# A fixed slot map for the next tile's stages is replaced by generators that are drained against per-engine budgets

## The chip, the cores and the metric

The kernel runs on the eight cores of one Trainium2 chip. Every core runs the same program on its own half of one of four sequences (4096 positions, plus 128 positions ahead of them). The metric is the device time of the slowest core in microseconds: 2267.27 us, the median of the runs before (lowest 2266.68).

## The reference

```python
def reference(x, ...):                       # x: (4, 8192, 1024) float32, one layer
    y = rms_norm(h, mix_norm_g[l])
    z = y @ w_in[l] + b_in[l]                # 2048 columns: value | gate | u | v, 512 each
    out_a = silu(layer_norm(causal_dwconv31(value * sigmoid(gate))))
    out_b = gelu(u) * (tril(w_spatial) @ layer_norm(gelu(v)) + b_spatial)   # blocks of 128
    h = h + concat[out_a, out_b] @ w_out[l]
    y2 = rms_norm(h, ffn_norm_g[l])
    gate, val = split(causal_dwconv3(y2 @ w_up[l]))     # 2 x 2816 columns
    h = h + (silu(gate) * val) @ w_down[l]
    return rms_norm(h, final_norm_g)
```

## The kernel before

**Tiles and stages.** Everything is held transposed: 128 channels on the partitions, positions along the free axis. A core works through a halo of 128 positions (tile 0, which only feeds the convolutions) and eight tiles of 512 positions. For each tile there are three parts. The *mixer part* is an RMSNorm (`rms_stages`, mode "y1"), the input projection (`s_in` for units 0 to 2, `s_invv` for unit 3), the gMLP path (`s_vln`, `s_vln_d`, `s_sp`), the 31-tap convolution as 31 diagonal matmuls for each of four chunks (`s_conv`), its LayerNorm (`s_st2`, `s_lna`), the output projection (`s_out` for units 4 and 5) and a second RMSNorm (mode "y2"). The *feed-forward part* is 17 slots (`ffn_slots`, L539): 11 up units (slots 0 to 10) of two pairs each (`s_pair`, L546) and 6 down groups (`s_down`, L630; slots 11 to 16). The last part is the final RMSNorm (mode "final") and the store. An RMSNorm has four stages: `s_sq` (eight Square activations into `mx`), `s_stat` (eight matmuls with ones), `s_y` (Ln, then Exp with scale -0.5), `s_yd` (eight DVE multiplies).

**A pair.** 16 matmuls of 512 columns fill two PSUM banks. ACT reads each bank twice with Identity (`acc`, `bb`), DVE adds the shifted third tap and small corrections at the edge (`uh`, `corr`), POOL adds `bb` into `acc`. Then ACT runs Silu on the gate's `acc`, which waits for POOL, and POOL multiplies gate and value into `g`. In tile 1 a pair has a few more instructions for the halo, and its weights come by POOL's DMA queue.

**Order.** A planner (`_Prog`) appends each operation to its engine's stream as the Python program reaches it, and works out the semaphore waits from the tiles read and written. So each engine runs strictly in the order in which the program was written out. The feed-forward slots of tile ti are written in order, and the stages of the tile after it are put behind slots by a fixed list, whole stage by whole stage (the final norm of the tile before goes behind slots 0 to 2, its store behind slot 4):

```python
SLOT_MAP = [5, 6, 6, 7,                    # first norm: s_sq, s_stat, s_y, s_yd
            8, 8, 9, 9, 10, 11, 12,        # s_in(0..2), s_invv, s_vln, s_vln_d, s_sp
            12, 12, 13, 13,                # four s_conv
            13, 14, 14, 15, 15,            # s_cev, s_st2, s_lna, s_out(4), s_out(5)
            15, 16, 16, 16]                # second norm
```

So two convolutions and `s_sp` stand ahead of down group 13, two more convolutions ahead of 14, `s_st2` ahead of 15, both `s_out` ahead of 16, and the second norm's statistics and multiplies behind 16.

**Memory and queues.** Weights pass through a ring of four slots of 1 MB, one for each unit. `need(u)` makes sure that unit u is loaded and asks for the three units ahead. The first pass over the weights is loaded and cast by POOL's DMA queue and saved to DRAM scratch by SP's; later passes load the scratch by SP's queue. Loads of x (`load_x`) and stores of the output (`store_out`, L659) are issued on ACT's queue. PSUM has eight banks taken in rotation (`next_bank`); `hold=True` keeps a bank out of the rotation until `release`. Each of the two halves of the down projection holds four. The residual h lives in `xbuf`, two tiles deep; the final norm writes into `cu` and `vt`, which are also scratch of the mixer.

All engine operations come from helpers, so the profile's lines are those of the helpers: L130 activation, L134 tensor_tensor, L138 scalar_tensor_tensor, L142 tensor_scalar, L146 copy, L169 matmul, L175 DMA.

Of the kernel before, what the change touches and what calls it, by code (L numbers as in the profile page):

```python
# [15 lines left out]
HALO = 128  # L16
# [35 lines left out]
class _Prog:  # L52
# [9 lines left out]

    def op(self, eng, fn, reads=(), writes=(), sem=None, inc=1):
        deps = {}
# [100 lines left out]
def _MM(lst):  # L165
    def f(e):
        last = None
        for (o, l, r, st, sp) in lst:
            last = e.matmul(o, l, r, start=st, stop=sp)  # L169
        return last  # L170
    return f
# [9 lines left out]
def build_nc(nt=NT):  # L181
# [29 lines left out]
    with ExitStack() as es:  # L211
# [120 lines left out]

        def prefetch():
            for ent in pending[:NSLOT - 1]:
                if not ent[1]:
                    issue_load(ent[0])
                    ent[1] = True

        def need(u):
            assert pending and pending[0][0] == u, (u, pending[:3])  # L340
            prefetch()
            pending.pop(0)
            prefetch()

        def load_x(ti, c0, T):
            s = ti % 2
            P.op(_DBG.get("xq", "act"), _DMA([(xbuf[s][:, :, 0:T], xT_v[:, :, c0:c0 + T])]),
                 writes=[("x", s, k) for k in range(KD)], sem=f"xl{s}", inc=16)

# [3 lines left out]
        def rms_stages(ti, T, gcol, mode):  # L353
# [3 lines left out]

            def s_sq():
                for k in range(KD):
                    P.op("act", _ACT(out=mx[:, k, 0:T], in_=xs[:, k, 0:T], func=AF.Square),  # L360
                         reads=[("x", s, k)], writes=[("mx", k)])

            def s_stat():
                b = next_bank(hold=True)
                st["b"] = b
                P.op("pe", _MM([(psb[b][:, 0:T], onesm[:], mx[:, k, 0:T], k == 0, k == KD - 1) for k in range(KD)]),
                     reads=[("mx", k) for k in range(KD)] + ["onesm"], writes=[PS(b)])

            def s_y():
                b = st["b"]  # L370
                P.op("act", _ACT(out=st_r[:, 0:T], in_=psb[b][:, 0:T], func=AF.Ln, bias=vcol(C_EPSR), scale=1.0),
                     reads=[PS(b), "vecs"], writes=["st_r"])
                release(b)
                P.op("act", _ACT(out=st_r[:, 0:T], in_=st_r[:, 0:T], func=AF.Exp, scale=-0.5), reads=["st_r"], writes=["st_r"])

            def s_yd():
                for k in range(KD):
                    if mode == "final":
                        if k < 4:
                            dst, key = cu[:, k, 0:T], ("cu", k)  # L380
                        else:
                            dst, key = vt[:, k - 4, 0:T], ("vt", k - 4)
# [4 lines left out]
                    P.op("dve", _STT(out=dst, in0=xs[:, k, 0:T], scalar=vcol(gcol + k), in1=st_r[:, 0:T],  # L387
                                     op0=ALU.mult, op1=ALU.mult),
                         reads=[("x", s, k), "st_r", "vecs"], writes=[key])
            return [(s_sq, None), (s_stat, None), (s_y, None), (s_yd, None)]  # L390

        def mixer_stages(ti, T, is_halo):
# [6 lines left out]
            def s_in(u):  # L399
                def f():  # L400
                    slot = unit_slot[u]
                    sv = slotv(slot)
                    for ecl in range(4):
                        b = next_bank()
# [394 lines left out]
```

How the kernel before makes its waits and increments, by code:

```python
            def body(eng):  # L105
                for waits, fn, semname, inc in self.streams[engname]:
                    for sn, v in waits:
                        eng.wait_ge(sems[sn], v)
                    if fn is None:
                        continue
                    instrs = fn(eng)
                    if not inc:
                        continue
                    if not isinstance(instrs, (list, tuple)):
                        instrs = [instrs]
                    per = inc // len(instrs)
                    assert per * len(instrs) == inc
                    for ins in instrs:
                        ins.then_inc(sems[semname], per)
```

## Time and profile before

| what | value |
|---|---|
| median of the runs | 2267.27 us (2266.68 lowest) |
| the profiled execution | 2267.7 us |
| its span, first to last instruction, slowest core | 2266.1 us |
| span of the cores | 2257.6 to 2266.1 us |
| mean granted TensorE clock of the cores | 0.886 to 0.896 |
| busy share of the span: PE, ACT, DVE, POOL | 75%, 44%, 41%, 32% |
| chain that ended last: PE, DVE, ACT, POOL, issue | 36%, 23%, 20%, 9%, 9% |

The busy shares are averages over stages with different limits, and no engine is near full. The chain moves between PE, DVE, ACT and POOL, so it is read stage by stage: which wait ends last in each. In the timeline, a row's bracket is the time for which its engine sat idle before it and what ended that.

### The profile page before, as it was taken

To read this page: it belongs to the slowest core of one execution; us is meant where nothing else is said; L and a number is where in the kernel's file an instruction comes from. 1 tells how busy PE (TensorE), PEld (TensorE's weight loads), DVE (VectorE), ACT (ScalarE), POOL (GpSimd) and SP (SyncE) were. 2 spreads that over 40 slices of the span, in tenths; PEclk is the share of its full clock that TensorE was granted. 3 is DMA by queue.
4 is the path that set the end of the run, shared out by engine and by line. 5 is a ranking of instruction groups with operands and counts; after the bars stand their busy time and mean duration, and the time that the engine had idled before them with its cause. 6 is when DMAs were issued, how large, how long until landed. Compare 5 with 4: busy or idle time off the path is not lost.

```text
span 2266.1 us, 24357 instructions; the slowest of 8 cores (2257.6 to 2266.1 us)
## 1 busy us (share of the span) xinstructions
PE 1691.6 (75%) x7940; PEld 764.7 (34%) x7940; DVE 936.4 (41%) x2044; ACT 1005.3 (44%) x1606; POOL 732.4 (32%) x590
## 2 busy tenths in 40 slices
PE   2467667886588775897578875987768975787876
PEld 1323333432234322443234332443224432343332
DVE  3242344434443444523544344434445234443442
ACT  4322455325751366425552256514654255522671
POOL 1010575204630055202641046301552036410580
PEclk8688888999889997999889988999879998899998
DMA  9851795942431332313432233313423224322242
GB/s 198 215 112 12 113 173 112 197 129 90 152 112 56 111 137 105 130 56 112 149 112 93 93 119 123 129 54 112 151 81 126 75 97 146 113 91 93 93 149 74
DMA packets 103885, 260.35 MB, mean 115 GB/s; under 512 B 49488, under 2 KB 62672, under 8 KB 79440
## 3 DMA queue, kind: packets, MB, share of 16 engines
q1 hardware_dynamic: 28224, 201.13, 24.9%
q0 software_dynamic: 57728, 23.60, 9.4%
q10 hardware_dynamic: 17808, 34.08, 4.4%
q8 instruction: 64, 1.05, 0.2%
q14 instruction: 61, 0.50, 0.1%
HBM read 241.48 MB, written 40.89 MB: 125 GB/s over the span
## 4 chain that ended last, share of the span: by engine, by line
PE 36%; DVE 23%; ACT 20%; POOL 9%; issue 9%; DMA 2%; DVEq 1%; ACTq 1%; another core or an unknown queue 0%; POOLq 0%
PE ps L169 36%; POOL acc L134 8%; ACT acc L130 7%; DVE acc L138 6%; DVE y L138 4%; ACT bb L130 4%; ACT mx L130 3%; ACT L130 2%; DVE uh L146 2%; DMA ring<-w_in 2%; DVE vt L134 2%; DVE cu L134 2%; DVE cu L138 2%; DVE vlnz L134 1%; ACT st_r L130 1%
## 5 line engine op out<-in xcount | busy, mean ns | idle before, releaser
L169 PE MATMUL ps<-y,ring 128*128 128x512 bf16 (+1 forms) x3680 | 849.7, 394 | 279.8 <-DVE acc L138 83.6
L134 POOL TENSOR_TENSOR acc<-acc,bb 128x511 f32<-128x511 f32 x352 | 450.7, 1282 | 1172.1 <-DVE uh L146 1006.2
L169 PEld LDWEIGHTS ps<-y,ring 128*128 128x128 bf16 x3680 | 368.7, 103 | 753.5 <-issue 378.9
L130 ACT ACTIVATE acc<-ps,vecs_s 128x512 f32<-128x512 f32 x352 | 272.2, 773 | 173.2 <-PE ps L169 127.2
L169 PE MATMUL ps<-g,ring 128*128 128x512 bf16 x1408 | 314.4, 383 | 8.4 <-DVE acc L138 8.4
L138 DVE SCALAR_TENSOR_TENSOR acc<-ps,vecs_s,acc 128x510 f32<-128x510 f32 x352 | 263.4, 748 | 95.0 <-ACT bb L130 62.1
L146 DVE COPY uh<-ps 128x2 f32<-128x2 f32 x308 | 48.8, 159 | 480.1 <-ACT bb L130 479.5
L134 POOL TENSOR_TENSOR g<-acc 128x512 bf16<-128x512 f32 x176 | 226.9, 1289 | 47.5 <-ACT acc L130 25.0
L130 ACT ACTIVATE bb<-ps,vecs_s 128x512 f32<-128x512 f32 x352 | 241.9, 687 | 0.0
L130 ACT ACTIVATE acc<-acc 128x512 f32<-128x512 f32 x176 | 111.2, 632 | 286.3 <-POOL acc L134 285.9
L169 PE MATMUL ps<-a,diag 128*128 128x512 bf16 (+1 forms) x1116 | 229.8, 368 | 0.0
L130 ACT ACTIVATE cu<-ps,vecs_s 128x512 f32<-128x512 f32 (+1 forms) x108 | 65.3, 654 | 323.5 <-PE ps L169 285.5
L169 PEld LDWEIGHTS ps<-g,ring 128*128 128x128 bf16 x1408 | 138.7, 99 | 178.2 <-issue 15.2
L134 DVE TENSOR_TENSOR xb<-xb,ps 128x512 f32<-128x512 f32 (+1 forms) x136 | 86.0, 662 | 242.6 <-PE ps L169 242.6
L130 ACT ACT_TABLE_LOAD x97 | 124.5, 1283 | 133.0 <-POOL acc L134 59.4
L169 PE MATMUL ps<-mx,onesm 128*128 128x512 bf16 (+1 forms) x208 | 74.4, 527 | 144.0 <-ACT mx L130 137.6
L130 ACT ACTIVATE mx<-xb 128x512 bf16<-128x512 f32 (+1 forms) x208 | 106.3, 591 | 162.6 <-PE ps L169 130.1
L169 PE MATMUL ps<-mx,ring 128*128 128x512 bf16 (+1 forms) x576 | 126.8, 387 | 38.8 <-ACT mx L130 38.8
L169 PEld LDWEIGHTS ps<-a,diag 128*128 128x128 bf16 x1116 | 106.1, 100 | 119.2 <-issue 4.8
L138 DVE SCALAR_TENSOR_TENSOR y<-xb,vecs_s,st_r 128x512 bf16<-128x512 f32 (+1 forms) x144 | 104.6, 797 | 39.0 <-ACT st_r L130 39.0
L169 PEld LDWEIGHTS ps<-mx,ring 128*128 128x128 bf16 x576 | 57.5, 105 | 108.6 <-issue 55.3
L175 POOL DMA_DIRECT2D ring<-w_up x44 | 39.1, 906 | 169.6 <-PE ps L169 169.6
(56 smaller groups left out, 840.7 us busy)
## 6 DMA issues: line engine op xcount, KB each, us to landing
ring<-scr SPq DMA_DIRECT2D x167, 1024.0 KB, 4.8
scr<-ring SPq DMA_DIRECT2D x23, 1024.0 KB, 5.9
xb<-xT ACTq DMA_DIRECT2D x8, 2048.0 KB, 8.1
ring<-w_up POOLq DMA_DIRECT2D x44, 256.0 KB, 6.7
outT<-cu ACTq DMA_DIRECT2D x8, 1024.0 KB, 4.2
outT<-vt ACTq DMA_DIRECT2D x8, 1024.0 KB, 7.3
ring<-w_in POOLq DMA_DIRECT2D x4, 1024.0 KB, 36.9
ring<-w_down POOLq DMA_DIRECT2D x4, 1024.0 KB, 18.6
```

The costliest lines, as they stand in the source:

```text
L130: return lambda e: e.activation(**kw)
L134: return lambda e: e.tensor_tensor(**kw)
L138: return lambda e: e.scalar_tensor_tensor(**kw)
L146: return lambda e: e.tensor_copy(**kw)
L169: last = e.matmul(o, l, r, start=st, stop=sp)
L175: return lambda e: [e.dma_start(out=o, in_=i) for o, i in pairs]
```

## The change

Stages become Python generators that yield after each operation with a booked cost: 0.65 for any ACT or DVE operation, 0.225 for each matmul. A class `Drip` holds a queue of the next tile's stages. After each up pair (before: after each slot of two pairs) and after each down group, `drain` writes out operations from the queue until the budget of one engine is used up. Stages that need a ring slot may start only behind the second pair of a unit or behind a down group. Two marks stand in the queue: `vt_done` behind `s_vln_d`, `cu_done` behind `s_lna`. Ahead of slots 13 and 16 the queue is drained without a budget until such a mark is met. A barrier keeps the second norm's `s_yd` behind the last up pair. The queue of a tile begins with the load of x, the final norm of the tile before, a gap of one pair and its store, and goes on with the next tile's stages in the old order. The program is written out twice, first dry to learn the order of the units.

Besides: loads of x and stores go to SP's queue; banks used by a stage are held while it is written out; the down projection's result goes to `vt` and `cu` instead of back into `xbuf` (`hout`), and the final norm works on these in place; `need` and a new `close` keep a ring slot from being refilled while its unit is still being written out.

```diff
     def op(self, eng, fn, reads=(), writes=(), sem=None, inc=1):
+        cost = 0.65
+        if eng == "pe":
+            cost = 0.225 * getattr(fn, "nmm", 8)
+        if self.dry:
+            return (eng, cost)
+        self._op(eng, fn, reads, writes, sem, inc)
+        return (eng, cost)
...
             def s_sq():
                 for k in range(KD):
-                    P.op("act", _ACT(out=mx[:, k, 0:T], in_=xs[:, k, 0:T], func=AF.Square),
-                         reads=[("x", s, k)], writes=[("mx", k)])
+                    ap, key = src(k)
+                    yield P.op("act", _ACT(out=mx[:, k, 0:T], in_=ap, func=AF.Square), reads=[key], writes=[("mx", k)])
...
+            return [(s_in(0), 0), (s_in(1), 1), (s_in(2), 2), (s_invv, 3), (s_vln, None), (s_vln_d, None), (MARK, "vt_done"), (s_sp, None),
                     (s_conv(0), None), (s_conv(1), None), (s_conv(2), None), (s_conv(3), None),
+                    (s_cev, None), (s_st2, None), (s_lna, None), (MARK, "cu_done"), (s_out(4), 4), (s_out(5), 5)]
...
                     f0()
+                    yield 0
                     f1()
+                    yield 1
...
+        BUD_PAIR = _DBG.get("bud_pair") or {"act": 1.4, "dve": 1.4, "pe": 3.6, "sp": 9, "pool": 9}
+        BUD_DOWN = _DBG.get("bud_down") or {"act": 4.0, "dve": 5.5, "pe": 7.0, "sp": 9, "pool": 9}
...
+            def drain(self, budget, until=None, allow_units=True):
+                bud = dict(budget) if budget is not None else None
+                while self.q or self.gen is not None:
+                    if self.gen is None:
+                        head = self.q[0]
...
+                        if head[0] == MARK:
+                            self.q.pop(0)
+                            if until is not None and head[1] == until:
+                                return
+                            continue
...
+                        if head[1] is not None and not allow_units:
+                            return
+                        fn, u = self.q.pop(0)
+                        if u is not None:
+                            need(u)
+                        self.gen_unit = u
+                        self.gen = fn()
+                    try:
+                        eng, cost = next(self.gen)
+                    except StopIteration:
...
+                        continue
+                    if bud is not None:
+                        bud[eng] -= cost
+                        if bud[eng] <= 0:
+                            return
...
+                if ti > 1:
+                    _, pc0, pT, _ = tiles_sched[ti - 1]
+                    drip.add(rms_stages(ti - 1, pT, C_G3, "final"))
+                    drip.add([(GAP, 1), (store_out(ti - 1, pc0, pT), None)])
                 if ti + 1 <= NT_:
...
+                    drip.add(r1 + mixer_stages(ti + 1, nT, False) + r2[:3] + [(BARRIER,)] + r2[3:])
+                for si, (fn, u) in enumerate(slots):
+                    if si == 13:
+                        drip.drain(None, until="vt_done")
+                    if si == 16:
+                        drip.drain(None, until="cu_done")
+                    if u is not None:
+                        need(u)
+                    is_up = si < 11
+                    for part in fn():
+                        drip.tick()
+                        if si == 10 and part == 1:
+                            drip.up_done = True
+                        if (not is_up) or part == 1:
+                            close(u)
+                        drip.drain(BUD_PAIR if is_up else BUD_DOWN, allow_units=(not is_up) or part == 1)
+                drip.up_done = True
+                drip.drain(None)
```

## Rows read from the trace of the kernel before

**Rows 1.** the page's first line: span and instructions of the profiled core

```profile
span 2266.1 us, 24357 instructions; the slowest of 8 cores (2257.6 to 2266.1 us)
```

**Rows 2.** windows, tiles 1 and 4: busy us (count), PEclk, DMA share, GB/s

```profile
243.00:520.00 277.00, 221.57 (x1265) 102.19 (x1264) 117.30 (x276) 116.06 (x194) 113.87 (x100) 0.90 0.68 137
1041.50:1304.20 262.70, 204.48 (x908) 90.48 (x908) 113.04 (x240) 120.89 (x184) 84.88 (x66) 0.90 0.30 109
```

**Rows 3.** timeline, tile 4, one pair: start, us, engine, op [idle <-releaser]

```profile
1101.47 0.76 ACT L130 ACTIVATE acc<-ps,vecs_s 128x512 f32<-128x512 f32 x1
...
1105.69 0.63 ACT L130 ACTIVATE acc<-acc 128x512 f32<-128x512 f32 x1 [1.63 <-POOL acc L134]
...
1106.23 0.76 ACT L130 ACTIVATE acc<-ps,vecs_s 128x512 f32<-128x512 f32 x1
...
1107.67 0.16 DVE L146 COPY uh<-ps 128x2 f32<-128x2 f32 x1 [2.06 <-ACT bb L130]
```

**Rows 4.** timeline, tile 4: the norm's DVE blocks and what ACT waits for

```profile
1091.94 0.78 ACT L130 ACTIVATE acc<-ps,vecs_s 128x512 f32<-128x512 f32 x1 [7.18 <-DVE vt L138]
...
1147.56 7.39 DVE L138 SCALAR_TENSOR_TENSOR y<-xb,vecs_s,st_r 128x512 bf16<-128x512 f32 x8
...
1157.64 0.63 ACT L130 ACTIVATE acc<-acc 128x512 f32<-128x512 f32 x1 [6.80 <-POOL acc L134]
```

**Rows 5.** timeline of ACT, tile 4: function set changes around Silu

```profile
1070.60 0.63 ACT L130 ACTIVATE acc<-acc 128x512 f32<-128x512 f32 x1 [1.63 <-POOL acc L134]
...
1071.25 1.28 ACT L130 ACT_TABLE_LOAD   x1
...
1072.55 0.69 ACT L130 ACTIVATE st_r<-ps,vecs_s 128x512 f32<-128x512 f32 x1
...
1078.07 1.28 ACT L130 ACT_TABLE_LOAD   x1 [1.61 <-POOL acc L134]
...
1164.35 2.43 ACT L130 ACTIVATE cu<-ps,vecs_s 128x512 f32<-128x512 f32 x4
```

**Rows 6.** groups by line: ACT table loads, count, busy, mean ns, idle

```profile
L130 ACT ACT_TABLE_LOAD x97 | 124.5, 1283 | 133.0 <-POOL acc L134 59.4 <-PE ps L169 53.3 <-DMA xb<-xT 9.9
```

**Rows 7.** timeline, tile 4: the Squares of a norm and its statistics matmuls

```profile
1121.05 4.25 ACT L130 ACTIVATE mx<-xb 128x512 bf16<-128x512 f32 x8
...
1125.44 3.57 PE L169 MATMUL ps<-mx,onesm 128*128 128x512 bf16 x8 [11.75 <-ACT mx L130]
```

**Rows 8.** timeline of ACT, tile 4: first pair after the matmul block

```profile
1175.31 0.78 ACT L130 ACTIVATE acc<-ps,vecs_s 128x512 f32<-128x512 f32 x1 [8.53 <-PE ps L169]
```

**Rows 9.** timeline, tile 4 into 5: the tail, from the last Silu on

```profile
1208.55 1.28 ACT L130 ACT_TABLE_LOAD   x1
...
1219.26 3.18 PE L169 MATMUL ps<-wsm,vlnz 128*128 128x128 bf16 x32 [6.07 <-DVE vlnz L134]
...
1240.94 13.57 PE L169 MATMUL ps<-a,diag 128*128 128x512 bf16 x62
...
1255.26 1.26 ACT L130 ACTIVATE y<-ps,vecs_s 128x512 bf16<-128x512 f32 x2
...
1261.26 1.89 PE L169 MATMUL ps<-y,ones 128*128 128x512 bf16 x8
...
1273.23 15.57 PE L169 MATMUL ps<-mx,ring 128*128 128x512 bf16 x64 [3.18 <-ACT mx L130]
...
1288.90 4.27 ACT L130 ACTIVATE mx<-xb 128x512 bf16<-128x512 f32 x8 [15.93 <-PE ps L169]
...
1298.61 5.39 DVE L138 SCALAR_TENSOR_TENSOR y<-xb,vecs_s,st_r 128x512 bf16<-128x512 f32 x8 [2.03 <-ACT st_r L130]
...
1304.25 5.93 PE L169 MATMUL ps<-y,ring 128*128 128x512 bf16 x20 [8.54 <-DVE ctmp L134]
...
1309.42 0.78 ACT L130 ACTIVATE acc<-ps,vecs_s 128x512 f32<-128x512 f32 x1 [10.91 <-PE ps L169]
```

**Rows 10.** timeline of ACT at the head: the first Ln

```profile
21.06 0.37 ACT L130 ACTIVATE st_r<-ps,vecs_s 128x128 f32<-128x128 f32 x1 [8.12 <-DMA ident_s<-ident]
```

More of the change, by code:

```diff
@@ L335, in prefetch, with close @@
                 if not ent[1]:
+                    if slot_open[state["unit_seq"] % NSLOT]:
+                        return False
                     issue_load(ent[0])
                     ent[1] = True
+            return True
         def need(u):
             assert pending and pending[0][0] == u, (u, pending[:3])
+            if not pending[0][1] and slot_open[state["unit_seq"] % NSLOT]:
+                hooks["finish_current"]()
+                assert not slot_open[state["unit_seq"] % NSLOT]
             prefetch()
+            assert pending[0][1]
             pending.pop(0)
+            slot_open[unit_slot[u]] = True
+            prefetch()
+        def close(u):
+            slot_open[unit_slot[u]] = False
             prefetch()
@@ L346, in load_x, with hout @@
             s = ti % 2
-            P.op(_DBG.get("xq", "act"), _DMA([(xbuf[s][:, :, 0:T], xT_v[:, :, c0:c0 + T])]),
+            P.op("sp", _DMA([(xbuf[s][:, :, 0:T], xT_v[:, :, c0:c0 + T])]),
                  writes=[("x", s, k) for k in range(KD)], sem=f"xl{s}", inc=16)
+        MARK = "mark"
+        def hout(k, T):
+            if k < 4:
+                return vt[:, k, 0:T], ("vt", k)
+            return cu[:, k - 4, 0:T], ("cu", k - 4)
         def slotv(slot):
@@ L408, in f @@
                         if u == 0:
-                            P.op("act", _ACT(out=cu[:, ecl, 0:T], in_=psb[b][:, 0:T], func=AF.Sigmoid,
+                            yield P.op("act", _ACT(out=cu[:, ecl, 0:T], in_=psb[b][:, 0:T], func=AF.Sigmoid,
                                              bias=vcol(C_BIN + 4 + ecl), scale=1.0),
@@ L662, in f @@
                 oc = c0 - HALO
-                P.op(_DBG.get("xq", "act"), _DMA([(outT_v[:, 0:4, oc:oc + T], cu[:, :, 0:T]), (outT_v[:, 4:8, oc:oc + T], vt[:, :, 0:T])]),
-                     reads=[("cu", k) for k in range(4)] + [("vt", k) for k in range(4)], writes=[("out", ti)],
-                     sem=f"os{s}", inc=32)
+                yield P.op("sp", _DMA([(outT_v[:, 0:4, oc:oc + T], vt[:, :, 0:T]), (outT_v[:, 4:8, oc:oc + T], cu[:, :, 0:T])]),
+                           reads=[("cu", k) for k in range(4)] + [("vt", k) for k in range(4)], writes=[("out", ti)],
+                           sem=f"os{s}", inc=32)
@@ L718, in build_nc @@
-        _, lc0, lT, _ = tiles_sched[NT_]
-        plan += rms_stages(NT_, lT, C_G3, "final")
-        plan.append((store_out(NT_, lc0, lT), None))
-        for fn, u in plan:
-            if u is not None:
-                pending.append([u, False])
-        for fn, u in plan:
-            if u is not None:
-                need(u)
-            if _DBG.get('trace_stage'):
-                _DBG['trace_stage'](getattr(fn, '__qualname__', str(fn)))
-            fn()
+        GAP, BARRIER = "gap", "barrier_up"
@@ new lines, in build_nc, with need, close @@
+        unit_order = []
+        real_need = need
+        P.dry = True
+        real_close = close
+        def need(u):
+            unit_order.append(u)
+            unit_slot[u] = 0
+        def close(u):
+            pass
+        run_program()
+        P.dry = False
+        need = real_need
+        close = real_close
+        state.update({"bank": 0, "unit_seq": 0, "held": set()})
+        unit_in_scr.clear()
+        unit_slot.clear()
+        for u in unit_order:
+            pending.append([u, False])
```

243 lines of the change are left out of this document (148 added, 95 removed).

## The prediction

> **What bounds the kernel now.** First the page and the table by stage [rows 1, 2]: tiles 2 to 7 are alike, 262.7 us each (tile 1's stretch is 277, tile 8 has no next tile). In one such tile PE is busy 204.5 us, ACT 120.9, DVE 113.0, POOL 84.9. No engine is full, so the average names no bound; the timeline of one tile does, cut in two.
>
> In the **up stretch** (22 pairs of `s_pair`) ACT paces. One undisturbed pair takes 1106.23 - 1101.47 = 4.76 us of ACT [rows 3]: four Identity activations, a 1.63 us wait for POOL's add, and Silu. PE needs 16 x 13.57/62 (0.219 each, the conv row of [rows 9]) = 3.5 us for the same pair and runs ahead until PSUM is full. Whatever else ACT does or waits for is added to 4.76. From tile start (first Identity) to the 22nd Silu's end are 262.7 - 100.9 = 161.8 us, where 100.9 is 1208.53 to 1309.42 [rows 9]; 22 x 4.76 = 104.7; so 57.1 us are additions.
>
> In the **tail** (1208.53 to the next tile's first Identity) PE paces, with waits of 6.07, 3.18 and 8.54 us [rows 9]: for the gMLP LayerNorm, for the conformer LayerNorm (already covered in part by a down group that stands between), and for the RMSNorm before the next tile.
>
> **Where the additions sit.** Eight Squares cost 4.25 us [rows 7]. A block of eight DVE multiplies of 7.39 us stands in DVE's queue ahead of the next pair's DVE work, and ACT loses about 7 us for each of two such blocks [rows 4]. Sigmoid wants its block of eight matmul groups first: 8.53 us [rows 8]. And each change of function set costs a table load: Silu ends at 1071.23, the load starts at 1071.25, Ln at 1072.55, so 1.3 us a switch [rows 5]. The load back to Silu starts only after the 1.61 us wait for POOL, so that wait does not hide it [rows 5]. There are 97 loads in all [rows 6], 12 in a steady tile.
>
> **What the change emits.** The costs booked are 0.65 for an ACT or DVE op and 1.8 for eight matmuls; an up pair's budget (1.4, 1.4, 3.6) lets through three ACT ops, or three DVE ops, or two PE groups, and stops there. Counting in a steady tile (D1 is what follows pair 1):
> - D1 to D3: eight Squares of the last norm (tile before), its statistics matmuls, Ln. D4: Exp and three multiplies; D5, D6: five more; D7: store.
> - D7 to D12: the same for the next tile's first norm. D12 starts `s_in(0)`.
> - Sigmoid falls in D12, D13, D14 (1, 2, 1); `s_in(1)` in D14 to D16; Gelu in D16 to D21 (1, 2, 2, 1, 1, 1); D22: Ln, Exp and 3 of 16 DVE ops of `s_vln_d`.
> - The first down slot lets nine DVE ops through, the second the last four, and then pops the mark `vt_done` as it goes on into `s_sp`. At slot 13, `drain(None, until="vt_done")` therefore never meets that mark: it empties the queue. All of `s_sp`'s rest, four convolutions, LayerNorm, both `s_out` and the second norm stand on PE ahead of the third down group; slots 14 to 16 have nothing to interleave.
>
> **Up stretch, step by step, on ACT.**
> 1. Table loads. Ln and Exp now lie in two different drains with a Silu between: 4 loads per norm (before 2), two norms: +4. Sigmoid three excursions, Gelu six: 18 loads (before 4): +14. So 30 a tile, not 12: +18 x 1.28 = 23.0 us of ACT, all in the up stretch, all in series.
> 2. The DVE blocks go. Three multiplies of 7.39/8 = 0.92 us [rows 4] nearly fit the 2.06 us in which DVE idles in a pair [rows 3]; they and the wait for Exp make the next pair about 1.2 us late, once per norm.
> 3. A new wait: Ln directly follows its own Squares, so ACT now waits out the statistics matmuls, 3.57 us after a PE idle [rows 7] and 0.1 to return: 3.7 per norm. Before, two pairs lay between.
> 4. A norm thus costs 4.25 + 3.7 + 4 x 1.28 + 0.75 + 0.6 + 1.2 = 15.6. Before: 4.25 + 2 x 1.28 + 1.3 + about 7 = 15.1 and, with the first, DMA issues on ACT that now stand on SP. The bounds: with Ln's wait gone, 11.9; with all three multiplies late each time, 18.
> 5. D12: the first `s_in` group waits for the last two multiplies, which stand behind pair 12's DVE work (that ends 1105.6 - 1101.5 = 4.1 us after the pair began [rows 3]; two multiplies of 0.85, between 5.39/8 and 7.39/8, make it 5.8), then takes 3.57 after idle [rows 7]; the second group and half of pair 13 (1.75 each) follow, so pair 13's first Identity comes at 12.9 instead of 4.76: +8.1. D13 to D22's Silu: 3.8 + 3.2 + 1.3 + 1.9 + 3.8 + 3.8 + 3 x 3.2 + 1.3 = 28.7, each 1.28 per load and 0.6 per activation [rows 5]. Sum 36.8.
>
> New up stretch: 104.7 + 1.3 (first Silu's load) + 15.6 + 15.6 + 36.8 = 174.0, so **+12.2**. The three fine-grained gains (two DVE blocks, the PE block) are real but smaller than loads and waits.
>
> By the Trainium skill, "ScalarE: Activation LUTs", section "What ACT_TABLE_LOAD costs", a switch costs a load of about 1283 ns and a drain of about 1380 ns more. The load's length agrees with the trace, the drain does not: load and Ln follow within 0.02 us [rows 5]. The same page ("Table sets: the hidden batching unit") advises batching calls by set, which speaks against this change.
>
> **Tail, step by step, from the 22nd Silu's end** [rows 9]. `s_sp` starts as before at 10.7 (it waits for the same 16 DVE ops). Then 3.1 (`s_sp`), 27.1 (four convolutions), 2.0 (wait for the last evictions, 1254.51 to 1256.52, until now under a down group), 1.9 (`s_st2`), 10.1 (LayerNorm chain, 1263.15 to 1273.23, all of it now PE idle; before, a 7 us down group covered most), 15.6 (`s_out`), 4.6 (eight Squares, which reuse `mx` and so can't start sooner; before under a down group), 3.5 (statistics at the lower clock), 112 down matmuls at 0.219: 24.5. The second norm's Ln, Exp and multiplies (about 10 us) now run under these downs: the 8.54 us wait goes, and the first Identity follows 1.9 us after PE's start instead of 5.2. Sum 105.0 against 100.9: **+4.1**. Were the LayerNorm chain hidden, it would be -6 a tile; nothing on PE stands there to hide it.
>
> **Sum.** Steady tile +16.3, six of them (2 to 7): +98. Tile 1 has no last norm, and its mixer runs six drains earlier, so its `s_vln_d` hides under pairs; up about +10, tail about -2: +8. Tile 8 only has the last norm: 0. The x loads and stores moved to SP: nothing, bounded by +5 at the head, since the first Ln waits 8.12 us for constants anyway [rows 10]; the store waits for D6's multiplies with ring loads behind it, but these run three units ahead. Edits costed at nothing: the bank holds act while the program is written out and leave the rotation of banks as it is but for banks held over a pair (at most two of eight); a ring slot is refilled later, but at least two units ahead of its use, some 13 us against the one or two pairs (3.5 us each) that PE runs ahead. Total +106 on the profiled run's 2267.7 (1.6 more than its span; the median of the runs, 2267.27, is the same), 2373.7, taken as **2370 us**, 4.5% longer. About 2% is what a measurement of this kernel can tell from no change.
>
> **Rivals.**
> - A, not slower: the loads back to Silu run during the wait for POOL. 14 of the loads lie there, 17.9 us a steady tile, 15 in tile 1: 2370 - 123 = **2247**. It decides if the load does not inherit Silu's wait; the row with 1.61 us ahead of the load speaks against it. Chance 0.07.
> - B, the same time: PE keeps its lead, so that Ln and the first Sigmoid find their matmuls done. 7.4 + 6.2 us a steady tile, 10 in tile 1: 2370 - 92 = **2278**. For it: before, Ln never waited. Against: the Squares it needs are queued directly ahead. Chance 0.14.
> - A and B both, or a gain I don't see: 2155, faster. Chance 0.10.
> - C, still slower: a switch away from Silu or back empties ACT for as long again as the load lasts. 1.28 us more for each of 18 x 6 + 16 added loads is 159: **2529**. The 0.02 us on either side of the load [rows 5] speak against. Chance 0.06. The page named above has such a drain as a rule; by its figure the sum would be 171 more.
> - Forecast: 0.63, its own range 2335 to 2410.
>
> Chances: slower 0.63 + 0.06 = 0.69; same 0.07 + 0.14 = 0.21; faster 0.10. The range runs from A to the forecast's upper end with a little for extra waits at the lower clock: 2240 to 2420.
>
> **What would show it.** Some 220 table loads instead of 97; ACT's line with Ln waiting over 3 us for PE in the up stretch; in each steady tile, four convolutions and both `s_out` on PE with no down matmul between, a 10 us PE gap ahead of `s_out`, and no gap ahead of the next tile's first pair; steady tiles near 279 us. I am wrong if down groups still stand between the convolutions (the mark was met), if loads overlap the wait for POOL, or if pairs beside Sigmoid and Gelu take much less than 8 us.

## The result and the profile after

The changed kernel takes 2516.8 us (median), the kernel before 2267.8 in the same rounds: 1.1105 times as long, 95% interval 1.1088 to 1.1122 (in some executions of either kernel the cores of one die ran at a lower granted clock and up to 5% longer; they are left out of the ratio). The direction was forecast, the size was not: 249 us more instead of 106.

The page of the changed kernel, first line and busy times; then the row of table loads in the groups by line:

```profile
span 2515.2 us, 24350 instructions; the slowest of 8 cores (2506.0 to 2515.2 us)
PE 1730.8 (69%) x7940; PEld 772.6 (31%) x7940; DVE 955.0 (38%) x2044; ACT 1171.7 (47%) x1734; POOL 739.1 (29%) x590
L141 ACT ACT_TABLE_LOAD x225 | 288.7, 1283 | 368.6 <-POOL acc L145 185.1 <-PE ps L180 152.0 <-DMA xb<-xT 15.1
```

225 loads answer [rows 6] with its 97. No engine is near full: PE fell from 75% to 69% of the span, ACT rose from 44% to 47%. Each tile's start can be read from the write of `ctmp`. Timeline of DVE, the start of tiles 2, 3 and 8:

```profile
561.64 0.20 DVE L145 TENSOR_TENSOR ctmp<-uh,vecs_s 128x44 f32<-128x44 f32 x1
...
858.66 0.20 DVE L145 TENSOR_TENSOR ctmp<-uh,vecs_s 128x44 f32<-128x44 f32 x1
...
2343.82 0.20 DVE L145 TENSOR_TENSOR ctmp<-uh,vecs_s 128x44 f32<-128x44 f32 x1
```

The same writes in the kernel before, tiles 2 and 8 (tile 3 starts at 778.36):

```profile
515.63 0.20 DVE L134 TENSOR_TENSOR ctmp<-uh,vecs_s 128x44 f32<-128x44 f32 x1
...
2092.70 0.20 DVE L134 TENSOR_TENSOR ctmp<-uh,vecs_s 128x44 f32<-128x44 f32 x1
```

So the head and tile 1 give 46.0 us of the excess, six steady tiles 205.1 (297.0 each against 262.8: 34.2 more, where 16.3 was forecast), and tile 8 gives 2 back. Windows of one steady tile, of its up stretch and of its tail (window, length, then busy us of PE, PEld, DVE, ACT, POOL with counts, PEclk, DMA share, GB/s):

```profile
1155.84:1452.86 297.02, 211.53 (x909) 92.21 (x908) 114.22 (x241) 144.23 (x202) 85.55 (x66) 0.85 0.26 96
1156.78:1340.19 183.41, 124.85 (x521) 53.01 (x520) 75.13 (x164) 122.42 (x169) 84.28 (x65) 0.82 0.31 114
1340.19:1453.79 113.60, 86.67 (x391) 39.20 (x390) 39.10 (x76) 21.80 (x33) 1.27 (x1) 0.89 0.19 69
```

Against [rows 2] ACT is busy 23.3 us longer in a tile, 18 loads by 1.28, and the tile is 34.2 longer: even if every load were in series they would not fill it. The up stretch is 183.4 (forecast 174.0, before 161.8), the tail 113.6 (forecast 105.0, before 100.9).

**The up stretch.** PE and ACT around the last norm's statistics, then around the first Sigmoid (timeline: start, us, engine, op, in brackets the idle time before and its releaser):

```profile
1175.45 1.13 ACT L141 ACTIVATE mx<-cu 128x512 bf16<-128x512 f32 x2
1180.38 1.28 ACT L141 ACT_TABLE_LOAD   x1 [3.80 <-PE ps L180]
1181.68 0.69 ACT L141 ACTIVATE st_r<-ps,vecs_s 128x512 f32<-128x512 f32 x1
1184.13 0.78 ACT L141 ACTIVATE acc<-ps,vecs_s 128x512 f32<-128x512 f32 x1 [1.77 <-PE ps L180]
...
1176.73 3.57 PE L180 MATMUL ps<-mx,onesm 128*128 128x512 bf16 x8 [13.14 <-ACT mx L141]
1180.10 6.10 PE L180 MATMUL ps<-y,ring 128*128 128x512 bf16 x26
...
1253.46 12.72 PE L180 MATMUL ps<-y,ring 128*128 128x512 bf16 x45 [15.27 <-DVE y L149]
...
1257.16 1.28 ACT L141 ACT_TABLE_LOAD   x1 [5.58 <-PE ps L180]
...
1263.47 0.78 ACT L141 ACTIVATE acc<-ps,vecs_s 128x512 f32<-128x512 f32 x1 [4.32 <-PE ps L180]
```

PE idles 13.14 us for the Squares that have just been given to ACT. The next pair's 16 matmuls stand behind the statistics in PE's order. So ACT waits twice: 3.80 for the statistics, and 1.77 for that pair. The same happens at the first in-projection, where PE waits 15.27 for multiplies just given to DVE, and ACT 5.58 and 4.32 behind it.

The kernel before has a slot, two pairs, at each of these places: its Squares stand behind slots 0 and 5 and the statistics behind 1 and 6, the first norm's multiplies behind slot 7 and the first in-projection behind 8. So PE has the matmuls of two pairs to do before it can be held. The new queue kept the order of the stages, but not these gaps. The groups by line sum it: the statistics matmuls, changed kernel above, before below (count, busy, mean ns, idle before them):

```profile
L180 PE MATMUL ps<-mx,onesm 128*128 128x512 bf16 x192 | 80.9, 597 | 283.8 <-ACT mx L141 283.8
```

```profile
L169 PE MATMUL ps<-mx,onesm 128*128 128x512 bf16 x192 | 72.5, 546 | 128.8 <-ACT mx L130 122.4 <-ACT uh L130 6.5
```

**The tail.** Timeline of PE and DVE from the last Silu on:

```profile
1350.91 3.57 PE L180 MATMUL ps<-wsm,vlnz 128*128 128x128 bf16 x32 [5.42 <-DVE vlnz L145]
1354.28 27.26 PE L180 MATMUL ps<-a,diag 128*128 128x512 bf16 x124
1383.68 1.89 PE L180 MATMUL ps<-y,ones 128*128 128x512 bf16 x8 [2.14 <-ACT y L141]
1395.65 15.71 PE L180 MATMUL ps<-mx,ring 128*128 128x512 bf16 x64 [10.09 <-ACT mx L141]
1415.86 3.21 PE L180 MATMUL ps<-mx,onesm 128*128 128x512 bf16 x8 [4.50 <-ACT mx L141]
1418.87 5.75 PE L180 MATMUL ps<-g,ring 128*128 128x512 bf16 x24
1429.40 20.84 PE L180 MATMUL ps<-g,ring 128*128 128x512 bf16 x88 [4.79 <-DVE vt L145]
...
1421.96 5.39 DVE L149 SCALAR_TENSOR_TENSOR y<-xb,vecs_s,st_r 128x512 bf16<-128x512 f32 x8 [9.81 <-ACT st_r L141]
1427.27 2.47 DVE L145 TENSOR_TENSOR vt<-xb,ps 128x512 f32<-128x512 f32 x4
```

Four convolutions without a down matmul between, 2.14 and 10.09 us of PE idle, the Squares, and no wait ahead of the next tile: as forecast, row by row. Not forecast is 4.79: the four adds that free the down groups' banks stand on DVE behind the second norm's eight multiplies.

**Tile 1.** Timeline of POOL and PE:

```profile
400.78 7.08 POOL L187 DMA_DIRECT2D ring<-w_up  x8
...
414.14 6.28 PE L180 MATMUL ps<-y,ring 128*128 128x512 bf16 x16 [18.14 <-DMA ring<-w_up]
```

Two units' weights are asked for together at 400.78, and PE waits 18.1 us for them; with two shorter ones it waits 23.2 in this tile (5.8 to 25.6 on the eight cores). The kernel before has no such wait there, on any core.

### The profile page after: what moved, and what is told of

The parts are those of the page before. It is cut to its first block, busy times and chain, and to the rows that moved or that the text cites. A ratio compares the mean times of both kernels' runs of the same rounds, so it can differ in the third digit from the quotient of the medians.

```text
span 2515.2 us, 24350 instructions; the slowest of 8 cores (2506.0 to 2515.2 us)
## 1 busy us (share of the span) xinstructions
PE 1730.8 (69%) x7940; PEld 772.6 (31%) x7940; DVE 955.0 (38%) x2044; ACT 1171.7 (47%) x1734; POOL 739.1 (29%) x590
## 4 chain that ended last, share of the span: by engine, by line
PE 37%; ACT 24%; DVE 18%; issue 9%; POOL 8%; DMA 2%; DVEq 1%; another core or an unknown queue 0%; ACTq 0%; POOLq 0%
PE ps L180 37%; POOL acc L145 7%; ACT acc L141 7%; ACT L141 6%; DVE acc L149 6%; ACT mx L141 4%; ACT bb L141 3%; DVE y L149 3%; DVE uh L157 2%; DMA ring<-w_in 2%; DVE cu L145 2%; DVE vt L145 2%; ACT cu L141 1%; DVE vlnz L145 1%; ACT st_r L141 1%
## 5 line engine op out<-in xcount | busy, mean ns | idle before, releaser
L145 POOL TENSOR_TENSOR acc<-acc,bb 128x511 f32<-128x511 f32 x352 | 456.8, 1298 | 1383.1 <-DVE uh L157 1204.0
L141 ACT ACT_TABLE_LOAD x225 | 288.7, 1283 | 368.6 <-POOL acc L145 185.1
L180 PE MATMUL ps<-g,ring 128*128 128x512 bf16 x1408 | 336.1, 403 | 58.1 <-DVE vt L145 32.3
L180 PE MATMUL ps<-mx,onesm 128*128 128x512 bf16 (+1 forms) x208 | 82.9, 575 | 304.2 <-ACT mx L141 304.2
L180 PEld LDWEIGHTS ps<-g,ring 128*128 128x128 bf16 x1408 | 144.1, 103 | 250.6 <-issue 106.2
L180 PE MATMUL ps<-mx,ring 128*128 128x512 bf16 (+1 forms) x576 | 132.0, 398 | 88.0 <-ACT mx L141 88.0
L149 DVE SCALAR_TENSOR_TENSOR y<-xb,vecs_s,st_r 128x512 bf16<-128x512 f32 (+1 forms) x144 | 111.8, 840 | 124.0 <-ACT st_r L141 124.0
L141 ACT ACTIVATE mx<-xb 128x512 bf16<-128x512 f32 (+1 forms) x144 | 72.8, 578 | 135.3 <-PE ps L180 135.2
L180 PEld LDWEIGHTS ps<-mx,onesm 128*128 128x128 bf16 x208 | 25.3, 133 | 351.4 <-issue 348.8
L145 DVE TENSOR_TENSOR acc<-acc,corr 128x2 f32<-128x2 f32 x308 | 79.1, 257 | 32.4 <-DVE acc L149 0.5
## 6 DMA issues: line engine op xcount, KB each, us to landing
ring<-w_down POOLq DMA_DIRECT2D x4, 1024.0 KB, 17.2
```

What stands on the lines that cost most here:

```text
L141: return lambda e: e.activation(**kw)
L145: return lambda e: e.tensor_tensor(**kw)
L149: return lambda e: e.scalar_tensor_tensor(**kw)
```

## The experiments

One line a run; the span is that of the profiled execution, "tile" the mean of the six steady tiles.

| run | edit | span, us | tile, us | table loads |
|---|---|---|---|---|
| before | | 2266.1 | 262.8 | 97 |
| after | the change | 2515.2 | 297.0 | 225 |
| e1 | after, one function set | 2363.7 | 275.7 | 1 |
| e2 | before, one function set | 2181.7 | 252.6 | 1 |
| e3 | after, mark met | 2503.6 | 296.8 | 225 |
| e4 | after, a pair between Squares and statistics | 2397.6 | 280.0 | 197 |
| e5 | after, a pair between statistics and Ln | 2509.5 | 297.0 | 197 |
| e6 | after, the pair's two banks apart | 2469.2 | 290.2 | 225 |
| e7 | after, unit stages in one piece | 2569.7 | 309.7 | 139 |
| e8 | after, norm behind the third down group | 2494.4 | 293.9 | 225 |
| e9 | e4 + e6 + e8 | 2349.0 | 273.4 | 197 |
| e10 | before, Silu inside the next pair | 2130.3 | 245.6 | 97 |
| e11 | e9, Silu inside the next pair | 2227.2 | 256.2 | 197 |
| e12 | e11, and a pair ahead of the in-projection | 2134.9 | 242.2 | 179 |

**e1 and e2: what do the function sets cost?** In both kernels Sigmoid and Gelu become Silu, and Ln and Exp become Identity, so that no set changes. The values computed are then others; the operations, their sizes and their order stay.

```diff
-                yield P.op("act", _ACT(out=st_r[:, 0:T], in_=psb[b][:, 0:T], func=AF.Ln, bias=vcol(C_EPSR), scale=1.0),
+                yield P.op("act", _ACT(out=st_r[:, 0:T], in_=psb[b][:, 0:T], func=AF.Identity, bias=vcol(C_EPSR), scale=1.0),
...
-                            yield P.op("act", _ACT(out=cu[:, ecl, 0:T], in_=psb[b][:, 0:T], func=AF.Sigmoid,
+                            yield P.op("act", _ACT(out=cu[:, ecl, 0:T], in_=psb[b][:, 0:T], func=AF.Silu,
...
```

> The changed kernel with Sigmoid and Gelu replaced by Silu, Ln and Exp by Identity, so that one function set serves all of ACT (the values computed are others, the work is the same). Theory (the added function set changes cost their 1.28 us each in series on ACT): the 225 loads fall to a handful and a steady tile loses about 30 us, a little less than 30 x 1.28 = 38 since pairs 13 to 17, which carry 32 matmuls, then run at PE's 7 us: tile 297 to about 266, the whole about 2516 to 2290. Rival (loads mostly hidden behind the wait for POOL or for PE): a steady tile loses under 15 us, the whole stays above 2410.

> The kernel before with the same replacement: what function set changes cost there. Theory: 97 loads fall to a handful, a steady tile loses 10 to 14 us (12 loads, 11 of them on ACT's path), the whole about 2267 to 2180. Together with the run beside it: if all of the slowdown were loads, the two kernels would now take the same time; by the theory some 100 us of it stay, for the waits at the norms, the end of the tile and tile 1's weights.

e2's tile lost 10.2 us, as its theory had it. e1's lost 21.3, between its theory (about 30) and its rival (under 15). The sets cost the kernel before 84.4 us (2266.1 - 2181.7) and the changed one 151.5. So the 128 added loads, 164 us of ACT, are worth 67 us of time, 11 of the 34 us in a steady tile. With no set changes at all, the changed program is still 182 us longer. That leaves most of the excess to something other than the loads.

**e3: the mark.** A mark once passed is remembered, so that the drain ahead of the third down group doesn't empty the queue.

```diff
+                if until is not None and until in self.passed:
+                    return
...
                             self.q.pop(0)
+                            self.passed.add(head[1])
```

> The changed kernel with the drain at slots 13 and 16 returning at once where its mark has already been passed in this tile; so convolutions stand between down groups again, the LayerNorm chain runs beside the last down group, and the second norm is exposed at the tile's end again. Theory (one exposed wait is traded for another): the PE wait ahead of s_out falls from 10.1 to about 5 us and the 4.8 us wait for banks goes, but some 8.5 us come back ahead of the next tile: steady tile 297 to about 295.6, the whole within 20 us of 2516. Rival (emptying the queue at slot 13 is what costs): 8 us or more per tile, the whole under 2460.

The steady tile stays (296.8), as the theory had it. Down groups stand between the convolutions again. Timeline of PE, tail of a steady tile:

```profile
1394.44 5.34 PE L180 MATMUL ps<-g,ring 128*128 128x512 bf16 x23
1404.68 15.59 PE L180 MATMUL ps<-mx,ring 128*128 128x512 bf16 x63 [4.90 <-ACT mx L141]
1424.83 3.39 PE L180 MATMUL ps<-mx,onesm 128*128 128x512 bf16 x8 [4.56 <-ACT mx L141]
1436.75 1.86 PE L180 MATMUL ps<-y,ring 128*128 128x512 bf16 x4 [8.53 <-DVE ctmp L145]
```

The LayerNorm wait falls from 10.09 to 4.90, and the 8.5 us wait of [rows 9] is back, as no down matmul is left to cover the second norm. A cover was moved, not won. Only tile 1 got shorter: tile 2 starts at 546.2 instead of 561.6.

**e4 and e5: where does the norm lose?** The same one-pair gap, at two places of both norms that stand in the up stretch.

```diff
-                    drip.add(rms_stages(ti - 1, pT, C_G3, "final"))
+                    r3 = rms_stages(ti - 1, pT, C_G3, "final")
+                    drip.add(r3[:1] + [(GAP, 1)] + r3[1:])
...
-                    drip.add(r1 + mixer_stages(ti + 1, nT, False) + r2[:3] + [(BARRIER,)] + r2[3:])
+                    drip.add(r1[:1] + [(GAP, 1)] + r1[1:] + mixer_stages(ti + 1, nT, False) + r2[:3] + [(BARRIER,)] + r2[3:])
```

This is e4, with the gap between Squares and statistics. e5 has `[:2]` and `[2:]` in place of `[:1]` and `[1:]`, so that its gap stands between statistics and Ln.

> The changed kernel with one pair between the statistics matmuls and Ln in the first and the last norm; Ln and Exp then fall into one drain. By the prediction's step (ACT waits because Ln comes right behind its matmuls): 3.7 us and two loads (2.6) per norm go, 12.6 us per steady tile, the whole about 2435. By the rival (PE itself waits at the statistics matmuls for the Squares, so that the next pair's matmuls are late whatever ACT does meanwhile): the wait moves from Ln to the next pair's first Identity, about 7 us there, and only some 2 us per norm are gained: steady tile about 293, the whole about 2490.

> The changed kernel with one pair between the Squares and the statistics matmuls in the first and the last norm (the run with the pair behind the matmuls left the time as it was though it took 28 loads away). Theory (PE, which runs strictly in order, is held at the statistics matmuls by Squares that ACT has only just been given, and so loses the pairs that it ran ahead): with the next pair's matmuls ahead of the statistics, ACT no longer waits at all around Ln, a norm costs about 10 us instead of 17.6, a steady tile falls from 297 to about 282, the whole from 2515 to about 2410. Rival (the time at the norms is loads and DVE multiplies): as the run beside it, 2510.

Both spare the same 28 loads, and both end Ln's wait. e5 gains nothing, less than its theory (12.6 us) and also than its rival (about 4); e4 gains 17.0 us a tile. PE and ACT at the norm, e5:

```profile
1171.85 3.57 PE L180 MATMUL ps<-mx,onesm 128*128 128x512 bf16 x8 [13.15 <-ACT mx L141]
...
1179.29 0.78 ACT L141 ACTIVATE acc<-ps,vecs_s 128x512 f32<-128x512 f32 x1 [7.58 <-PE ps L180]
...
1184.19 1.28 ACT L141 ACT_TABLE_LOAD   x1
```

The 3.8 us in front of Ln have become 7.58 in front of the next pair. In the changed kernel, too, 7.55 us pass from the end of the last Square to that pair (1176.58 to 1184.13), with Ln's wait, its load and Ln inside them. So the wait never was Ln's. And in e4:

```profile
1135.58 3.57 PE L180 MATMUL ps<-mx,onesm 128*128 128x512 bf16 x8 [9.69 <-ACT mx L141]
...
1139.56 0.63 ACT L141 ACTIVATE acc<-acc 128x512 f32<-128x512 f32 x1 [1.64 <-POOL acc L145]
1140.20 1.28 ACT L141 ACT_TABLE_LOAD   x1
...
1142.96 0.78 ACT L141 ACTIVATE acc<-ps,vecs_s 128x512 f32<-128x512 f32 x1
```

PE still idles 9.69 us ahead of the statistics, but with one more pair finished, and ACT works on that pair meanwhile; around the norms it waits for PE nowhere. Of the 17.0 us, 11.7 are the waits that are gone (3.80 and 1.77, 3.80 and 2.30) and 5.1 the four loads. In e5 the same four loads brought nothing. What counts is not PE's idle time but what PE has ready when it is held.

**e6: the pair as two operations.** The 16 matmuls of a pair are one operation with one semaphore; here each bank has its own.

```diff
-                    lst += [(psb[bv][:, 0:T], wv(k), y[:, k, 0:T], k == 0, k == KD - 1) for k in range(KD)]
-                    P.op("pe", _MM(lst), reads=yk + [("ring", slot)], writes=[PS(bg), PS(bv)])
+                    P.op("pe", _MM(lst), reads=yk + [("ring", slot)], writes=[PS(bg)])
+                    lst = [(psb[bv][:, 0:T], wv(k), y[:, k, 0:T], k == 0, k == KD - 1) for k in range(KD)]
+                    P.op("pe", _MM(lst), reads=yk + [("ring", slot)], writes=[PS(bv)])
```

> The changed kernel with a pair's 16 matmuls written as two operations of eight, so that ACT may start on the first bank when eight are done. The prediction took it that way; in the trace of the changed kernel the first Identity comes after all 16. Theory (each of the four places of a tile where PE has lost its lead costs ACT eight matmuls, 1.75 us, more than forecast: tile start, two norms, first Sigmoid): 7 us per steady tile, 297 to about 290, the whole 2515 to about 2465. Rival (ACT's start doesn't matter there, since it then waits for the second bank): within 10 us of 2515.

6.9 us a tile, as the theory had it. After the first Sigmoid the pair's Identity waits 1.57 us for PE, where it was 4.32. It shows what a lost lead costs: with no pair in stock, ACT pays the whole length of the operation that it waits for. What the same edit would give in the kernel before, no run shows.

**e7: larger pieces, fewer loads.** A stage that holds a weight unit is written to its end once begun.

```diff
-                        if bud[eng] <= 0:
+                        if bud[eng] <= 0 and self.gen_unit is None:
```

> The changed kernel in which a stage that needs a weight unit (the input projections, output projections) is written out whole once it has begun; norms and DVE stages stay in small pieces. Theory (small pieces of those stages cost function set changes and hold a ring slot for many pairs): Sigmoid is one excursion instead of three, Gelu two instead of six, about 19 loads a tile instead of 30; the mixer runs ahead so that its LayerNorm's DVE ops lie beside pairs and the tail starts some 7 us earlier; tile 1's weights come in time (about 20 us there); against it PE's blocks come back: steady tile 297 to about 280, the whole about 2390. Rival (small pieces are worth their price): time rises above 2515.

86 loads fewer and 12.7 us a tile more. All of the in-projection now stands on ACT between pair 12 and pair 13, whose first Identities are 44.2 us apart, where the changed kernel has 17.3. Timeline of ACT:

```profile
1251.96 0.76 ACT L141 ACTIVATE acc<-ps,vecs_s 128x512 f32<-128x512 f32 x1
...
1296.16 0.76 ACT L141 ACTIVATE acc<-ps,vecs_s 128x512 f32<-128x512 f32 x1
```

The pairs behind it, with fewer pieces and loads, win back 14 of these 27 us. The spatial matmuls now come into the up stretch too, behind a LayerNorm that DVE has just begun; the pair behind them takes 11.9 us, where the changed kernel has 8.6. Timeline of PE, then PE's waits for `vlnz` (total, times, longest), which are 69.1 in the changed kernel:

```profile
1333.17 1.01 PE L180 MATMUL ps<-wsm,vlnz 128*128 128x128 bf16 x8 [21.49 <-DVE vlnz L145]
...
PE ps L180 <- DVE vlnz L145: 166.3, 9, 21.5
```

By the Trainium skill, "ScalarE: Activation LUTs", section "Table sets: the hidden batching unit", calls are to be batched by set; here the order with 139 loads is slower than the one with 225, as the longer pieces kept the pairs waiting. Tile 1 is the part that gains (tile 2 starts at 540.0): on seven of the eight cores PE doesn't wait for `w_up` at all, on one for 2.3 us. So the late weights of tile 1 come with the small pieces. The reason is read from the program: a unit's stage that is spread over pairs keeps its ring slot, and the loads behind it are asked for late.

**e8: the second norm's multiplies after the third down group.** The barrier that lets them out opens one slot later, and so the four adds stand ahead of them on DVE.

```diff
-                        if si == 10 and part == 1:
+                        if si == 13:
                             drip.up_done = True
```

> The changed kernel with the barrier of the second norm's multiplies moved from the last up pair to the third down group, so that DVE adds that group's result first and frees its four banks. Theory (PE's 4.8 us wait ahead of down group 14 is for these banks, which DVE frees only after eight multiplies): a steady tile falls by 4.8 us to about 292, the whole to about 2480. Rival (that wait only moves to the next tile's start, where the multiplies are then late): no change.

3.1 us a tile of the 4.8 expected; PE's wait for the banks falls from 4.79 to 2.25.

**e9: the three together.**

> After with three edits together: a pair between the Squares and the statistics matmuls of both norms, the pair's two banks as two operations, the second norm's multiplies only after the third down group. Theory (three separate holds of PE, each with its own place): the gains add, 16.9 + 6.9 + 3.3 = 27 us a steady tile, 297.0 to about 270, total about 2325 to 2335. Rival (all three give back the same lead of PE, so that one of them gets most of it): steady 276 to 280, total 2375 or more. Either way the tile stays above the 262.8 of the kernel before, as the added table loads and the second hold of PE ahead of the first in-projection remain.

27.0 (17.0 + 6.9 + 3.1) was the sum, 23.6 is measured: mostly separate places, with a little in common. The ratio to before falls to 1.037 (1.035 to 1.039). 10.6 us a tile remain over the kernel before. That is near the 11.1 that e1 and e2 give to the loads, but it doesn't lie where loads are. In the mean of the six tiles the up stretch is 164.0 (before 162.1) and the tail 109.4 (before 100.8): 8.6 of the 10.6 are in the tail, where PE still waits 10.08 ahead of `s_out`. In the up stretch e9 has made up for the loads and for the hold at the in-projection, which it still has.

**e10: the pair's own wait.** The prediction read a pair of 4.76 us with 1.63 of waiting for POOL [rows 3]. Here each pair's Silu, and the product behind it, are written after the first two Identities of the next pair, in the kernel before.

```diff
                         P.op("act", _ACT(out=bb[:, 0:T], in_=psb[pb][:, 0:T], func=AF.Identity, bias=0.0, scale=cw(1, v)),
                              reads=[PS(pb), "vecs"], writes=[BK + (v,)])
+                        if v == 0 and late:
+                            late.pop()()
...
-                    P.op("act", _ACT(out=ag[:, 0:T], in_=ag[:, 0:T], func=AF.Silu), reads=[AK + (0,)], writes=[AK + (0,)])
...
+                    def silu():
+                        P.op("act", _ACT(out=ag[:, 0:T], in_=ag[:, 0:T], func=AF.Silu), reads=[AK + (0,)], writes=[AK + (0,)])
...
+                    late.append(silu)
+                    if jj == NFC - 1:
+                        late.pop()()
```

> The kernel before, with one edit: each pair's Silu and the product behind it are written after the first two Identities of the next pair (the last pair's directly). Theory (ACT paces the up stretch with 4.76 us a pair, of which 1.63 is a wait for POOL's add that two Identities of the next pair can fill): a pair falls to what POOL's three operations or PE's 16 matmuls need, 3.6 to 4.0 us, so 22 x 0.8 to 1.1 = 17 to 25 us less in a steady tile, 262.8 to 238 to 246, total 2100 to 2150. Rival (the pair is paced by the chain through two sets of buffers, ACT to DVE to POOL and back, and not by ACT's order): no change, 2255 to 2270.

0.941 of the kernel before (0.939 to 0.943), 17.2 us a steady tile, within what the theory had. Timeline of ACT, two pairs:

```profile
1071.10 0.76 ACT L130 ACTIVATE acc<-ps,vecs_s 128x512 f32<-128x512 f32 x1
...
1072.75 0.78 ACT L130 ACTIVATE acc<-ps,vecs_s 128x512 f32<-128x512 f32 x1 [0.32 <-POOL g L134]
...
1074.00 0.63 ACT L130 ACTIVATE acc<-acc 128x512 f32<-128x512 f32 x1
1074.52 0.78 ACT L130 ACTIVATE acc<-ps,vecs_s 128x512 f32<-128x512 f32 x1
...
1078.60 0.78 ACT L130 ACTIVATE acc<-ps,vecs_s 128x512 f32<-128x512 f32 x1
```

A pair takes 3.42, then 4.08 us; Silu waits in neither, and what is left (0.32 here) is POOL's product, which still holds the buffer that the next pair writes. With three operations of 1.27 us, POOL now needs 3.8 a pair.

**e11 and e12: the same in the mended kernel.** e12 also puts a pair between the first norm's multiplies and the in-projection.

```diff
-                    drip.add(r1[:1] + [(GAP, 1)] + r1[1:] + mixer_stages(ti + 1, nT, False) + r2[:3] + [(BARRIER,)] + r2[3:])
+                    drip.add(r1[:1] + [(GAP, 1)] + r1[1:] + [(GAP, 1)] + mixer_stages(ti + 1, nT, False) + r2[:3] + [(BARRIER,)] + r2[3:])
```

> The three mended edits of the run before, with the same later Silu. Theory (the pieces written between two pairs now stand on ACT between a pair's last Identity and its Silu's place, and fill the wait for POOL): 20 to 28 us a steady tile below the kernel with the three edits, near 245, total 2115 to 2170. Rival (in the changed kernel the pairs beside the pieces wait for PE and not for POOL, so that the wait filled is not on the path): 5 to 10 us less a tile, total about 2280.

> As the run before, and a pair also between the last multiplies of the first norm and the first matmuls of the in-projection. Theory (matmuls written right behind the multiplies that feed them hold PE, 11 us at pair 13): 5 to 9 us a steady tile less than the run before. Rival (the work moves one pair later and meets the end of the up stretch with the chain to the spatial matmuls): the same within 2 us or up to 5 us more.

The later Silu gives 17.2 us a tile here too, between its theory (20 to 28) and its rival (5 to 10). The gap then gives 14.0, more than theory or rival had. In e11 the first Identities of pairs 12 and 13, between which the in-projection begins, are 17.5 us apart, in e12 4.7. PE at the first in-projection, e9 above (the view ends at 1180) and e12 below:

```profile
1174.59 5.61 PE L180 MATMUL ps<-y,ring 128*128 128x512 bf16 x18 [10.55 <-DVE y L149]
```

```profile
1075.89 43.29 PE L180 MATMUL ps<-y,ring 128*128 128x512 bf16 x192 [3.46 <-DVE uh L157]
```

In e9 PE is held 10.55 us by multiplies that DVE has just been given. In e12 it waits 3.46 us, and for DVE's read of a pair's bank (`uh`), so it has run ahead of the pairs; then it runs through pairs and in-projection, 192 matmuls, without a break.

e11 stands at 0.984 of the kernel before (0.982 to 0.986). e12's time (2137 us, a single time, so no interval) is that of e10 (2134, median), although it has 82 more table loads, 105 us of ACT. Its steady tile is 3.4 us shorter than e10's: 11.9 less in the up stretch (132.0 against 143.9) and 9.2 more in the tail (110.9 against 101.7), both as means. Its head and tile 1 are 28.5 us longer; PE waits 29.0 us for late weights there, in e10 it doesn't. So with the gaps put back the interleaving by budget costs little or nothing in all. It is no comparison of the two orders alone, since e12 has the pair's two banks apart and e10 has not, and what the order would give beyond the map, no run shows. Both beat the two kernels compared here.

## Why the prediction was right in direction and wrong in size

The forecast lacked about 143 us: 9.4 in each of six up stretches (56), 8.6 in each of six tails (52), 38 in the head and tile 1 (46.0 instead of 8), less 2 in tile 8. The steps that failed are 3 and 5, the down groups of the tail, and the edits costed at nothing. By the prediction's steps, in a steady tile:

- **Table loads, step 1.** The count was right: about 220 forecast, 225 measured. As rows of ACT they also stand where they were put: the ten pairs behind the first Sigmoid took 76.7 us, forecast 76.3. But 23.0 is not what they cost against the kernel before: with and without set changes the difference is 11 us a tile, and in e5 28 loads less bring nothing. What stands in series on ACT is not for that reason worth its length: where ACT waits for PE next, a load comes free.
- **Ln's wait, step 3, failed in its mechanism.** Its 3.7 stands in the trace as 3.80. But the step put the wait down to Ln and took its end as the end of the matter, with what PE has ready after it put at nothing. What was late next is the pair behind the statistics in PE's order, 1.77 and 2.30 us more at the two norms. The norms cost 17.6 and 18.1 instead of 15.6 (pairs 1 to 6, 1156.78 to 1204.25, less 6 x 4.76 and the first Silu's 1.3; pairs 7 to 11, to 1246.14, less 5 x 4.76). e4, with a pair between Squares and statistics, takes 17.0 of these 35.7 us away, e5, with a pair ahead of Ln, none.
- **The first Sigmoid, step 5.** Pair 12 took 17.33 us (1246.14 to 1263.47), forecast 12.9. The step let pair 13 begin after half of its matmuls; both banks share one semaphore, so ACT waits for all 16. e6, with the banks apart, takes 2.8 of the 4.4 us away. Another 1.5 is that PE starts the in-projection 7.3 us after the pair's first Identity, forecast 5.8. With the norms' 4.5 these are the up stretch's 9.4 us of error.
- **The tail** was right in each row up to the second norm. Then the down groups took 31.2 us instead of 24.5: the adds behind eight multiplies (4.79), which the prediction had at nothing, and slower matmuls, 20.84 for 88. The last 1.8 is again the pair's single semaphore: first Identity 3.7 us after PE's start, not 1.9. In sum 8.6 us of error.
- **Edits costed at nothing.** The later refill of ring slots was one of them. PE waits 23.2 us for weights in tile 1, where they come from the inputs by POOL's loads; the steady tiles show none of it. No run took this wait away alone, so how much of the 38 us it bears stays open.
- **Rivals.** A fell: a load back to Silu stands behind the wait for POOL, [1.62 <-POOL] in e4 as in [rows 5]. C fell: 1181.68 follows 1180.38 by 1.30, load and no more; that its 2529 is near the measured time is chance. B named the right mechanism, PE's lead, but as a possible gain at no cost; nothing in the changed program gave PE that lead, and e4 had to make it.
- **A reading.** The 6.80 us behind the second block of multiplies [rows 4] include the 1.63 that every pair waits for POOL, so that block cost 5.2, not about 7. No term of the sum rests on it.

By stretch the 249 us are the head and tile 1 (46), six up stretches (6 x 21.1 in the mean), six tails (6 x 13.1) and tile 8 (-2). By cause they can't be added up. Without set changes 67 of them are gone (e1, e2). The three edits of e9 take 166 away, but 28 loads go with them, and one of the three, the bank split, mends something that the kernel before has too.

The Trainium skill, "ScalarE: Activation LUTs", section "What ACT_TABLE_LOAD costs", counts a drain of about 1380 ns beside a load of about 1283; the load agrees (1283 in both kernels), the drain is seen nowhere in these traces.

## What to carry to other kernels

When work is dripped into a paced loop, check each piece not for its own length but for what stands behind it on the same engine: a matmul written right behind its producers holds every pair behind it, and one loop step between the two was enough here to hide that (17.0 us a tile at the norms, 14.0 at the in-projection). A fixed map that is replaced may hold such steps without saying so; look for them before it goes. Before pricing table loads or any operation "in series", ask whether its engine would have waited there anyway; take the operation out in both versions and compare. And look at the loop's own step first: moving one Silu by half a step was worth 17.2 us a tile, as much as the best single mend of the work around it (e4).

## What the runs showed of the hardware that was not expected

Not expected was that the granted clock moves with the order of the work. The same eight statistics matmuls, windows of PE in the changed kernel (after 13.14 us of idle) and in e12 (after 2.83), columns as in the windows above:

```profile
1176.73:1180.30 3.57, 3.57 (x9) 1.28 (x10) 0.00 (x0) 0.00 (x0) 0.92 (x1) 0.50 0.00 0
```

```profile
1023.34:1025.23 1.89, 1.89 (x9) 0.87 (x10) 0.98 (x3) 1.89 (x4) 1.73 (x2) 1.00 0.75 316
```

At a granted clock of 0.50, the 1.2 GHz level, they take 3.57 us; at 1.00, the 2.4 GHz level, 1.89. Over a steady tile the mean is 0.90 before [rows 2], 0.85 after and 0.92 in e12 (its tile from 1004.87 to 1247.45). So a hold of PE can cost more than its own length: behind 13.14 us of idle the work started at the lower level, behind 2.83 it did not. How much of the excess that is, no run took apart.
